# Reordering VectorE and ScalarE between two projections, and the last pairs of a mixture of experts

## The edit

Four edits.

1. RWKV, ScalarE: the copy of projection 12 goes ahead of `one_over_norm(0)`, and `squared_keys(1)` goes right behind that, ahead of `identities(0)`. VectorE: the mix of projection 12 and `raw_keys(1)` go ahead of `decayed_keys(0)`.
2. DSA, VectorE: in each round the copy of projection n out of its bank goes ahead of `normed(n - 1)`.
3. MoE, all engines: behind step 22 the loop is written out. TensorE's order becomes `turn(23)`, `turn_hidden(21)`, `down(20)`, `down(21)`, `up(22)`, first half of `up(23)`, `turn_hidden(22)`, second half of `up(23)`, `down(22)`, `turn_hidden(23)`, `down(23)`.
4. MoE, additions: VectorE makes all eight additions of `M.final`, in between its other work; ScalarE makes both rounded halves of the late outputs; ScalarE's scalings and GpSimd's additions are gone.

```diff
@@ rwkv_scalar
     decays(1)
+    exhaust(rwkv_project_scalar(act, K, LAST_KEY_FIRST[0:1]))
     one_over_norm(0)
+    squared_keys(1)
     identities(0)
-    exhaust(rwkv_project_scalar(act, K, LAST_KEY_FIRST[0:1]))
-    squared_keys(1)
     exhaust(rwkv_project_scalar(act, K, LAST_KEY_FIRST[1:2]))
@@ rwkv_vector
     decayed_receptance(0)
-    decayed_keys(0)
     exhaust(rwkv_project_vector(dve, K, LAST_KEY_FIRST[0:1]))
     raw_keys(1)
+    decayed_keys(0)
     exhaust(rwkv_project_vector(dve, K, LAST_KEY_FIRST[1:2]))
@@ dsa_vector
     for n in range(8):
+        head_raw_vector(dve, K, M, n)
         if n:
             normed(n - 1)
-        head_raw_vector(dve, K, M, n)
         side.fill(DSA_FILL)
@@ moe_tensor
-    def up(s):
+    def up(s, between=None):
...
+            if q == 1 and between is not None:
+                between()
...
+    turn(NPAIR - 1)
+    turn_hidden(STORED - 1)
+    down(STORED - 2)
+    down(STORED - 1)
+    up(STORED)
+    up(STORED + 1, lambda: turn_hidden(STORED))
+    down(STORED)
+    turn_hidden(STORED + 1)
+    down(STORED + 1)
@@ moe_scalar, down(n) of a late pair
-            act.wait_ge(at("moe", "down", n, 1), at("moe", "slot weight", u), at("moe", "turned", NPAIR - 1, 1))
-            act.activation(M.late[u][0][:, 512:D], bank("moe", "down", n, 1)[:, :], ACT.Copy, scale=M.w_slot[:, u:u + 1]).then_inc(
-                *done(S_.act, "moe", "late", "high", u, 1))
+            for half in range(2):
+                act.wait_ge(at("moe", "down", n, half), at("moe", "slot weight", u), at("moe", "turned", NPAIR - 1, 1))
+                act.activation(M.late[u][0][:, half * 512:(half + 1) * 512], bank("moe", "down", n, half)[:, :], ACT.Copy,
+                               scale=M.w_slot[:, u:u + 1]).then_inc(*done(S_.act, "moe", "late", "high", u, half))
...
+        if n == NPAIR - 1:
+            down(STORED - 1)
+        if 0 <= n - 1:
             up(n - 1)
-    for t, j in SHARED_ADDS:
-        act.wait_ge(at("moe", "final", t, j))
-        act.activation(M.final[t][j], M.final[t][j], ACT.Copy, scale=M.weight[j][:, t:t + 1]).then_inc(*done(S_.act, "moe", "final scaled", t, j))
+    up(STORED + 1)
+    down(STORED)
+    down(STORED + 1)
@@ moe_vector
+    turn(NPAIR - 1)
+    turn_hidden(STORED - 1)
+    down(STORED - 2)
+    down(STORED - 1)
+    up(STORED)
+    add(0, 0)
+    add(0, 1)
+    turn_hidden(STORED)
+    add(1, 0)
+    add(1, 1)
+    up(STORED + 1)
+    late_low(0, 0)
+    turn_hidden(STORED + 1)
+    late_low(0, 1)
+    add(2, 0)
+    add(2, 1)
+    late_low(1, 0)
     late_low(1, 1)
-    for t, j in OWN_ADDS:
-        add(t, j)
+    add(3, 0)
+    add(3, 1)
     for t in range(TT):
         add_late(t)
@@ moe_gpsimd
-    for t, j in SHARED_ADDS:
-        pool.wait_ge(at("moe", "final scaled", t, j), at("moe", "x", t, 0) if j else None)
-        pool.tensor_tensor(K.x[:, t, :], K.x[:, t, :], M.final[t][j], ALU.add).then_inc(*done(M.S.pool, "moe", "x", t, j))
```

More of the change, by code:

```diff
@@ L3167 @@
 SIDES = slice(0, HB), slice(HB, P)
-SHARED_ADDS = [(2, 0), (3, 0), (3, 1)]
-OWN_ADDS = [(1, 0), (1, 1), (2, 1)]
 FLOOR = 1.5 * 2 ** 23 * HB
@@ L3394, in turn_back @@
         i.then_inc(*done(S_.pe, "moe", "turned back", u))
-    for n in range(NPAIR + 3):
-        if n < NPAIR:
-            turn(n)
+    for n in range(NPAIR - 1):
+        turn(n)
         if 0 <= n - 3:
             down(n - 3)
-        if 0 <= n - 2 < NPAIR:
+        if 0 <= n - 2:
             turn_hidden(n - 2)
-        if 0 <= n - 1 < NPAIR:
+        if 0 <= n - 1:
             up(n - 1)
@@ L3470, in up @@
             over(n + 1)
-    for n in range(NPAIR + 3):
-        if n < NPAIR:
-            turn(n)
+    for n in range(NPAIR):
+        turn(n)
         if 0 <= n - 3:
             down(n - 3)
-        if 0 <= n - 1 < NPAIR:
+        if n == NPAIR - 1:
+            down(STORED - 1)
+        if 0 <= n - 1:
             up(n - 1)
-    for t, j in SHARED_ADDS:
-        act.wait_ge(at("moe", "final", t, j))
-        act.activation(M.final[t][j], M.final[t][j], ACT.Copy, scale=M.weight[j][:, t:t + 1]).then_inc(*done(S_.act, "moe", "final scaled", t, j))
+    up(STORED + 1)
+    down(STORED)
+    down(STORED + 1)
 def moe_vector(dve, K):
@@ L3583, in turn @@
             *done(S_.dve, "moe", "hgT", n, 1, frees=[("moe", "turn", n, 1)]))
[L3585 to L3588, removed]
     def late_low(u, half):
@@ L3596, in down @@
     def down(n):
[L3597 to L3600, removed]
         dve.wait_ge(at("moe", "down", n, 0), at("moe", "y stored", n - 2) if n >= 2 else at("moe", "h stored", n))
@@ L3669, in moe_vector @@
         side.fill(1)
[L3670 to L3673, removed]
+    side.drain()
+    turn(NPAIR - 1)
[15 more added lines that the diff above has]
+    late_low(1, 0)
     late_low(1, 1)
-    for t, j in OWN_ADDS:
-        add(t, j)
+    add(3, 0)
+    add(3, 1)
     for t in range(TT):
```

## The program it belongs to

```python
# RWKV-7, first block: keys are normalised per head of 64
kk = k * k_k
kk = kk / maximum(sqrt(sum(kk * kk, axis=-1)), 1e-12)
k = k * (1.0 + (a - 1.0) * k_a)
# DSA, second block: each head's queries and keys
qa = rmsnorm_2(qa.reshape(b, s, 8, 64), q_norm_g)
ka = rmsnorm_2(ka.reshape(b, s, 8, 64), k_norm_g)
score = einsum('bqhs,bqh->bqs', relu(idx_logits), iw)   # the best 128 are taken
# MoE, second block: 2 of 32 experts for each token
hid = silu(h @ w_gate[e]) * (h @ w_up[e])
out = sum_e gate[e] * (hid @ w_down[e])
x = x + out
```

## The kernel as it stood

| what | before |
|---|---|
| median of 3 runs | 1748.15 us (1746.96 to 1752.34) |
| the profiled execution's time | 1747.92 us |
| its span, first to last instruction | 1746.1 us |
| TensorE busy | 1656.5 us, 95% |
| VectorE busy | 752.6 us, 43% |
| ScalarE busy | 541.5 us, 31% |
| GpSimd busy | 91.0 us, 5% |
| mean granted clock of TensorE | 0.971 |

### Profiler output for the unedited kernel

The page is one execution under the profiler, slowest core; times in us unless marked ns, Lnnn a source line. Parts: engine busy times, 40 slices in busy tenths (PEclk is TensorE's granted clock), DMA queues, the critical chain, the costliest instruction groups (busy, mean ns, idle before and its releaser), DMA issues.

```text
span 1746.1 us, 24943 instructions
## 1 busy us (share of the span) xinstructions
PE 1656.5 (95%) x10357; PEld 1067.2 (61%) x10359; DVE 752.6 (43%) x1468; ACT 541.5 (31%) x957; POOL 91.0 (5%) x103
## 2 busy tenths in 40 slices
PE   7989998799999998999999999899999959999997
PEld 5547555389856687888888886343744843333333
DVE  1135344663532335654654541394434542222225
ACT  1253233522331224542542422541433311111111
POOL 0000000000000000100100100000000020000003
PEclk9988998899999999999999999899999979999999
DMA  7630130010214151223223043101040469999976
GB/s 238 150 92 1 37 133 1 1 51 4 90 59 145 60 195 59 99 83 112 98 80 102 20 146 103 48 2 49 1 145 1 160 249 345 392 392 377 378 277 241
DMA packets 126937, 227.60 MB, mean 130 GB/s; under 512 B 26253, under 2 KB 79127, under 8 KB 122729
## 3 DMA queue, kind: packets, MB, share of 16 engines
q1 hardware_dynamic: 115068, 203.24, 33.2%
q0 software_dynamic: 5728, 12.63, 2.0%
q10 hardware_dynamic: 6028, 10.14, 1.6%
HBM read 266.84 MB, written 21.01 MB: 165 GB/s over the span
## 4 chain that ended last, share of the span: by engine, by line
PE 90%; DVE 4%; ACT 3%; issue 1%; DMA 1%; ACTq 1%; DVEq 0%; POOLq 0%
PE bank L382 18%; PE bank L387 10%; PE bank L389 10%; PE bank L388 10%; PE bank L3362 10%; PE bank L3385 5%; PE bank L1339 5%; PE bank L654 3%; PE bank L1512 3%; PE bank L631 2%; PE bank L644 2%; PE bank L2833 2%; PE bank L3343 1%; PE bank L1557 1%; PE bank L1454 1%
## 5 line engine op out<-in xcount | busy, mean ns | idle before, releaser
L382 PE MATMUL bank<-hT,w 128*128 128x512 f32 (+4 forms) x640 | 205.2, 479 | 9.6 <-DVE dsa_tmp L534 7.5
L387 PE MATMUL bank<-h_hi,cut 128*128 128x512 f32 x464 | 184.4, 398 | 3.5 <-DVE h_lo L450 3.5
L388 PE MATMUL bank<-h_lo,cut 128*128 128x512 f32 x464 | 181.5, 391 | 0.0
L389 PE MATMUL bank<-h_hi,cut 128*128 128x512 f32 x464 | 181.4, 391 | 0.0
L382 PEld LDWEIGHTS bank<-hT,w 128*128 128x128 f32 (+3 forms) x640 | 98.5, 180 | 107.8 <-issue 95.8
L1999 DVE TENSOR_TENSOR cut<-w,cut 128x1024 fp32r<-128x1024 f32 x94 | 110.6, 1221 | 30.6 <-ACT cut L1992 30.6
L1992 ACT ACTIVATE cut<-w 128x1024 fp32r<-128x1024 f32 x94 | 94.0, 1048 | 68.5 <-PE bank L389 65.0
L1339 PE MATMUL bank<-hT,w 128*128 128x512 f32 x224 | 102.6, 605 | 0.0
L387 PEld LDWEIGHTS bank<-h_hi,cut 128*128 128x128 f32 x464 | 87.7, 189 | 23.2 <-DVE h_lo L450 3.6
L388 PEld LDWEIGHTS bank<-h_lo,cut 128*128 128x128 f32 x464 | 87.6, 189 | 19.6 <-issue 1.7
L389 PEld LDWEIGHTS bank<-h_hi,cut 128*128 128x128 f32 x464 | 87.6, 189 | 18.3
(11 more groups left out here) (553 smaller groups left out, 2627.8 us busy)
## 6 DMA issues: line engine op xcount, KB each, us to landing
wd<-in_w_exp_down SPq DMA_DIRECT2D x48, 1024.0 KB
w<-in_w_exp_gate SPq DMA_DIRECT2D x48, 512.0 KB, 9.2
w<-in_w_exp_up SPq DMA_DIRECT2D x48, 512.0 KB, 10.8
w<-in_w_up SPq DMA_DIRECT2D x22, 1024.0 KB, 7.6
slot_out<-n_h ACTq DMA_DIRECT2D x22, 512.0 KB
w<-in_w_in SPq DMA_DIRECT2D x5, 2048.0 KB, 7.9
w<-in_w_in SPq DMA_DIRECT2D x9, 1024.0 KB, 8.9
w<-in_w_out SPq DMA_DIRECT2D x4, 2048.0 KB, 8.0
```

The lines of the kernel that those rows point to most:

```text
L382: i = pe.matmul(out, lhs(k), rhs(k), start=(k == 0), stop=(k == n - 1))
L387: pe.matmul(out, lhsT[0], rhs[0], start=start, stop=False)
L388: pe.matmul(out, lhsT[0], rhs[1], start=False, stop=False)
L389: return pe.matmul(out, lhsT[1], rhs[0], start=False, stop=stop)
```

## On the chip

Change in run time: -1.5%.

The changed kernel takes 1721.17 us (median of 4 runs, 1719.22 to 1729.59) against 1747.56 us of the kernel before on the same chip (1746.29 to 1752.34): a ratio of 0.9853, 95% interval 0.9816 to 0.9891. The forecast of 1717.8 us was 3.4 us too low. The time lies in the whole range of 1713.5 to 1724 us, but above the narrower one that the forecast gave itself, 1714.5 to 1720.5; it is faster, as forecast. The profiled execution took 1722.08 us, its span is 1720.3 us (1746.1 before) and the mean granted clock 0.975 (0.971).

What follows compares the result with a forecast made beforehand. TensorE was taken as the bound, nine tenths of the chain that ended last. 11.5 + 14.2 + 4.6 = 30.3 us off 1747.92 gave 1717.6, or 1717.8 on the runs' scale; range 1713.5 to 1724.

Steps and rivals of the forecast that it cites:

- RWKV: RWKV keys: TensorE's 8.75 us wait for ScalarE's squares falls to nothing; 11.5 us taken, bounds 10.2 to 11.7.
- DSA: DSA heads: three TensorE waits (7.5 us) and low clock behind them (6.75 us) go; 14.2 us.
- MoE's end: MoE's end: earlier gathers and shorter additions let the last eight additions start at 1733.2 instead of 1737.83; 4.6 us.
- squares at 326.92: RWKV keys: ScalarE's squares predicted to end at 326.9, 0.4 us before TensorE needs them.
- the new wait of 0.28 us: RWKV keys: TensorE's wait for the first bank it needs back; the prediction took 0.2 us off for it.
- first three rivals: RWKV squares late: 1723.1, chance 0.09; a DSA stall stays: 1722.8, 0.07; MoE's end gains nothing: 1722.4, 0.06.
- The rivals: Squares late 0.09, DSA stall 0.07, MoE no gain 0.06; starved gathers, slower, 1753.4, 0.02; no change, 1748, 0.02.
- the first one: RWKV keys: squares 2.2 us late, TensorE waits and falls to low clock; 5.3 us lost, 1723.1; chance 0.09.
- nothing behind the three places goes by the wall clock: Stages behind the edits: weights are fetched when TensorE frees buffers, so an earlier stage keeps its length; no us subtracted.
- the low clock behind each old stall: Slow work behind waits: RWKV 3.78 against 1.99 and 8.29 against 7.0 us; DSA 6.75 us in all, counted as removed.
- A: Theory of the experiments, not the prediction: low clock in the attention falls as an execution happens to lie in time.

Runs made afterwards that it cites:

- E2: Kernel before with the RWKV edit alone (hunks of ScalarE and VectorE); 1737.93 us, ratio 0.9942.
- E3: Kernel before with the DSA edit alone (bank copy ahead of the earlier round's normed); 1737.25 us, ratio 0.9940.
- E4: Kernel before with the MoE edits alone, order and additions; 1744.25 us, ratio 0.9979.
- E9: Kernel before with the MoE additions edit alone, pairs in their old order; 1749.03 us, one run.
- E10: Changed kernel with three of eight MoE additions shared between ScalarE and GpSimd again, new pair order kept; 1726.34 us, one run.
- E11: The changed kernel once more, beside the version with the slot-weight sum a step earlier; 1721.64 us, ratio 0.9843.
- E7: Changed kernel with ScalarE's squares of the second pair of heads moved behind its four identity copies; 1722.31 us, ratio 0.9847.
- E8: Changed kernel with VectorE's sum of slot weights directly behind the comparison of the same bank, a step earlier; 1719.06 us, ratio 0.9835.
- E5: Changed kernel with 2 of 8 products of the attention's low-rank projection done once more ahead of the attention; 1725.43 us, ratio 0.9871.
- E6: Changed kernel with 4 of 8 products of the attention's low-rank projection done once more ahead of the attention; 1725.65 us, ratio 0.9872.
- E12: Version with VectorE's slot-weight sum a step earlier, run again beside the changed kernel; 1720.68 us, ratio 0.9834.

## Afterwards

### Why the prediction was right, and where 3.4 us are

**RWKV, DSA, MoE's end: right, by their mechanisms and in their sizes.** 11.5, 14.2 and 4.6 us in the profile after, each as worked out; the details met too (squares at 326.92, last additions at 35.92 us behind the transpose, the new wait of 0.28 us). E2, E3 and E4 show that each part has its term at its own place; E9 and E10, with one profile each, that MoE's 4.6 us belong to order and additions together, as the prediction's sum had it: it needed the early gathers and the short additions both.

**The range.** The 1721.17 us lie above the forecast's own range, in the part that the whole range had for the first three rivals, and none of them came. That the whole range holds the time is in so far luck: what raised it, clock lost in stages without an edit, had no term in it. The gap of 3.4 us between forecast and median is also no more than the interval of the result allows (0.9816 to 0.9891 of 1747.56 us: 1715.4 to 1728.5 us); the profile and E11 show that something is missing.

**The rivals.** None came. E7 shows that the first one's margin was real. Its price was that of low clock behind a wait of 8.75 us, put on one of 2.2; in E7 none of it came, in E8 1.6 us came behind a wait of 2.28.

**The step that failed** is "nothing behind the three places goes by the wall clock ... a stage that starts earlier keeps its length". The work and the waits of the later stages are the same; TensorE's clock in them is not. In the profile 4.4 us of 30.3 went there, most of it at the two places of low clock behind the DSA heads (2.4 and 1.7 us, of which 0.6 came back). E5, E6 and E7 show that the larger one, at the attention's opening, is no fixed part of the new order: it is in seven of the ten traces with the DSA edit, in three of these seven (E8, E11, E12) for a shorter time, absent from three, and from all four with the old DSA. That the new order always brings it is refuted; whether it makes it more likely, 14 profiles do not show.

**A second error, of size**, in the same direction: the low clock behind each old stall was priced from one execution as if it came with the stall. In E4 and E9 the old RWKV stretch is 1.5 us shorter, in E2, E4 and E9 the old DSA 1.5 to 1.7 us. With all profiles but E8's the terms are 10.0 to 11.5, 12.5 to 14.2 and 4.6, together 27.1 to 30.3; with E8's 63.2 us the first begins at 8.4 and the sum at 25.5. E11, the run with the tightest interval, gives 1747.82 x (1 - 0.9843) = 27.4 us (25.0 to 29.9): 30.3 lies outside.

**Open** stays what sets the clock's stretch in one execution. A is consistent with all ten traces of the new DSA order, and E11 has the stretch shorter with the same program; no run moved an execution in time without changing the program. The place in the span alone does not set it: the attention begins at 1202.56 us in E2 and 1202.50 in E3, at 1195.32 in E7 and 1195.02 in E12, and of each two only the second has the low stretch. E3 has the new DSA order and E2 the old, but E7 and E12 both have the new one. The Trainium skill ("TensorE: Matmul & The Clock Gate", Part 1) says that the chip's watch over TensorE's activity runs freely, so that one and the same kernel meets more or fewer slow products from run to run. The traces agree as far as they go: 71.6 to 73.1 us for one RWKV order, 308.6 to 314.4 us for one opening. Had I weighed that rule, the prediction's sum would have been a range and not 30.3 us alone.

### What to carry to other kernels

A wait on the engine that bounds the kernel could be priced here from one trace; the low clock behind it could not, since it came and went between executions of the same code. Take the wait as the sure part and the clock as a range from several profiles. After a change, cut the span at the same instructions in both traces, so that what a place gives and what an unchanged stage takes back are seen apart. When two edits free the same engine at the end of a chain, try each alone before crediting either: here 0.1 and 1.4 us alone are 4.6 together.

### What the hardware showed that was not expected

The opening, with no edit in it, takes 308.6 to 311.1 us in ten of the 14 profiles and 314.2 to 314.4 us in four (E5, E7, E9, E12). The busy times by stretch, of the changed kernel and of E7, differ in the granted clock from the first 40 us on:

```profile
0.00:40.00 40.00, 31.31 (x162) 22.92 (x163) 7.81 (x21) 8.23 (x16) 1.87 (x9) 1.00 0.78 247
...
110.00:150.00 40.00, 32.67 (x167) 24.69 (x168) 21.69 (x73) 20.10 (x52) 0.16 (x3) 0.74 0.30 75
```

```profile
0.00:40.00 40.00, 30.89 (x156) 23.08 (x157) 7.83 (x21) 7.67 (x15) 1.87 (x9) 0.96 0.78 247
...
110.00:150.00 40.00, 32.96 (x156) 23.76 (x155) 18.67 (x63) 18.30 (x43) 0.16 (x3) 0.62 0.32 79
```

1.00 and 0.74 against 0.96 and 0.62. The two openings are 4.7 us apart, more than the MoE edit is worth, before the first changed instruction runs.

And a stop of 1.68 us in E7 left the clock at full speed and one of 2.28 us in E8 did not, while the low clock in the attention came in a stretch with the same brackets in which it stayed away in other executions: the stop alone does not tell.
